# The sample group's mLSTM memory step: eight 8-token chunks per head become one 64-token chunk

### Which function is being tuned?

```python
def _mlstm_chunkwise(q, k, v, ig, lf, C0, n0, m0, chunk):
    ...
    def step(carry, xs):
        C, n, m = carry
        ...
        dmat = bcum[:, :, :, None] - bcum[:, :, None, :] + ih[:, :, None, :]
        dmat = jnp.where(causal, dmat, -jnp.inf)
        ...
        s = jnp.einsum('blhd,bshd->bhls', qc, kc) * w_intra
        num = jnp.einsum('bhls,bshe->blhe', s, vc) + jnp.einsum('bhl,bhed,blhd->blhe', w_inter, C, qc)
        den = jnp.sum(s, axis=-1) + w_inter * jnp.einsum('bhd,blhd->bhl', n, qc)
        den = jnp.maximum(jnp.abs(den), jnp.exp(-m_t))
        h = num / den.transpose(0, 2, 1)[..., None]
        ...
        C_new = a_prev[..., None, None] * C + jnp.einsum('bhs,bshe,bshd->bhed', ws, vc, kc)
        n_new = a_prev[..., None] * n + jnp.einsum('bhs,bshd->bhd', ws, kc)
        return (C_new, n_new, m_new), h
...
def _layer(x, c, conv_buf, C0, n0, m0, chunk, ...):
    ...
    x = x + 0.5 * g1 * _swiglu(h, w1_gate, w1_up, w1_down)
    u = _rmsnorm(x, norm_mix) * (1 + sc2) + sh2
    p = u @ w_in + b_in
    ...
    y, conv_new = _causal_dwconv(glu, conv_buf, w_dw, b_dw)
    ...
    hm, C, n, m = _mlstm_chunkwise(heads(q), heads(k), heads(v), ip, jax.nn.log_sigmoid(fp), C0, n0, m0, chunk)
    ...
    x = x + g2 * (z @ w_out)
    ...
    x = x + 0.5 * g3 * _swiglu(h, w2_gate, w2_up, w2_down)
```

### What does the change do?

The eight batches of a head become one chunk of 64 tokens, laid out on 128 partitions as four groups of 32: group j holds batches 2j and 2j+1 (e = 0 and 1) in its first 16 rows, the rest is zero. ScalarE writes these padded copies of q, k and v beside the usual eviction. The scores of all batches are one 128x128 product under a block-diagonal causal mask that GpSimd builds once. The read-out of the old memories is two pieces (e = 0, 1) of eight matmuls, each into its own group of 32 output rows (32 weight columns); the updates are eight pieces (e, pair of groups, feature half), each with two matmuls of 32 rows of weights, one into each bank. Four state tiles are loaded together per e. A head has 44 pieces instead of 64, two of them carried. The selection of a head's columns (a prelude on VectorE and a small matmul ahead of each section b) is made once for all heads, and the prompt's first chunk leaves out the read-out of the zero memory. The gated output now overwrites the v tiles instead of a tile of its own.

```diff
...
+            blocks = mask_s[:].rearrange("p (b t) -> p b t", t=TB)
+            pool.affine_select(out=blocks, in_=mask[:].rearrange("p (b t) -> p b t", t=TB), compare_op=ALU.is_ge, fill=MASKED,
+                               base=0, pattern=[[-TB, P // TB], [0, TB]], channel_multiplier=1).then_inc(tables, 1)
+            pool.wait_ge(tables, 6)
+            pool.affine_select(out=blocks, in_=blocks, compare_op=ALU.is_ge, fill=MASKED,
+                               base=TB - 1, pattern=[[TB, P // TB], [0, TB]], channel_multiplier=-1).then_inc(tables, 1)
...
             def load_state(h, b):
-                sp.wait_ge(st_out[b % 3], 16 * stores[b % 3]())
-                sp.dma_start(st[:, b % 3], st_dram(t_in["state"], h, b)).then_inc(st_in[b % 3], 16)
+                j = b // 2
+                if stores[j].n:
+                    sp.wait_ge(st_out[j], 16 * stores[j]())
+                sp.dma_start(st[:, j], t_in["state"][h, b]).then_inc(st_in[j], 16)
...
-CARRIED_AT = (0, 2, 6, 6)
+CARRIED_AT = (0, 6)
+QUADS = 4
...
+        q_pad = place("q_pad", [P, 2, 2, P], F32, r_s)
+        k_pad = place("k_pad", [P, 2, P], F32, r_s + 2048)
+        v_pad = place("v_pad", [P, 2, P], F32, r_s + 3072)
+        ktok_s = place("ktok_s", [P, HD], F32, r_s + 4096)
+        v_rows_s = place("v_rows_s", [P, 3, C1], F32, r_s + 5120)
+        vaug_s, vws_s = v_rows_s[:, 0, :], v_rows_s[:, 1:3, :]
+        dw_s = place("dw_s", [P, P], F32, r_s + 8224)
...
+            beside = {0: [("s", 0, 0)], 1: [("s", 0, 1), ("s", 0, 2), ("s", 1, 2)], 2: [("s", 2, 2), ("s", 3, 2)],
+                      4: [("s", 1, 1), ("s", 4, 2), ("s", 5, 2)], 5: [("s", 6, 2), ("s", 7, 2)], 6: [("s", 0, 3)]}
             out = []
             for i in range(NC):
-                out += [("p", i, 0)] + [("p", i - 1, 3)] * (i > 0) + [("p", i, 1), ("p", i, 2), ("s", i, 0)]
-                out += [("s", i - 1, 3)] * (i > 0) + [("s", i, 1), ("s", i, 2)]
-            return out + [("p", NC - 1, 3), ("s", NB - 1, 3)]
+                out += [("p", i, 0)] + [("p", i - 1, 3)] * (i > 0) + [("p", i, 1), ("p", i, 2)] + beside.get(i, [])
+            return out + [("p", NC - 1, 3)]
...
+        def pair_of(n):
+
+            return n // 4, 2 * ((n % 4) // 2), n % 2
...
+            def opening(h, kind, i):
...
+                    for e in range(2):
+                        for m in range(2):
+                            pe.matmul(bank_y[:, 0:P], k_of(m), q_pad[:, e, m, :], start=(e + m == 0), stop=(e + m == 2))
+                g = g_row[:, a:a + CH] if kind == "p" else g_pad[:]
+                pe.matmul(bank_y[:, P:2 * P], head_row[:, h, :], g, start=True, stop=False)
+                pe.matmul(bank_y[:, P:2 * P], ident[:], (mask if kind == "p" else mask_s)[:], start=False, stop=True).then_inc(y_full, 1)
+                pe.wait_ge(x_free, xu())
+                for n, src in enumerate((k_of(0), k_of(1), v_of(0), v_of(1))):
+                    last = pe.transpose(bank_x[:, n * P:(n + 1) * P], src, ident[:])
+                last.then_inc(x_full, 1)
...
+            def read_out(kind, i):
+                if kind == "p":
+                    a = i * CH
+                    pe.wait_ge(x_free, xu())
+                    if i:
+                        for m in range(2):
+                            last = pe.matmul(bank_x[:, 0:C1], qkvo[:, m, a:a + CH], c_cur[:, m, :], start=(m == 0), stop=(m == 1))
+                        last.then_inc(x_full, 1)
+                    pe.wait_ge(y_free, yu())
+                    pe.matmul(bank_y[:, 0:C1], dw[:], vaug[:], start=True, stop=True).then_inc(y_full, 1)
                     return
...
+                for j in range(QUADS):
+                    pe.wait_ge(st_in[j], 16 * sts[j].add())
+                pe.wait_ge(x_free, xu())
+                for m in range(2):
+                    for j in range(QUADS):
+                        q = slice(32 * j, 32 * j + 32)
+                        last = pe.matmul(bank_x[q, 0:C1], q_pad[:, i, m, q], st[:, j, m, :], start=(m == 0), stop=(m == 1))
+                last.then_inc(x_full, 1)
+                if i == 1:
+                    pe.wait_ge(y_free, yu())
+                    pe.matmul(bank_y[:, 0:C1], dw_s[:], vaug_s[:], start=True, stop=True).then_inc(y_full, 1)
+            def update(kind, i):
+                if kind == "p":
+                    parts = [(ktok[:, m * P:(m + 1) * P], vws[:]) for m in range(2)]
+                else:
+                    e, j0, m = pair_of(i)
+                    parts = [(ktok_s[32 * j:32 * j + 32, m * P:(m + 1) * P], vws_s[32 * j:32 * j + 32, e, :]) for j in (j0, j0 + 1)]
+                pe.wait_ge(x_free, xu())
+                pe.wait_ge(y_free, yu())
+                pe.matmul(bank_x[:, 0:C1], *parts[0], start=True, stop=True).then_inc(x_full, 1)
+                pe.matmul(bank_y[:, 0:C1], *parts[1], start=True, stop=True).then_inc(y_full, 1)
+            def closing(kind):
+                pe.wait_ge(x_free, xu())
+                pe.wait_ge(hs_ready, steps.add())
+                for m in range(2):
+                    last = pe.transpose(bank_x[:, m * P:(m + 1) * P], hs_of[kind][:, m * P:(m + 1) * P], ident[:])
+                last.then_inc(x_full, 1)
...
+                    samples = slots[:, s, 2, LP:LP + NB * TB]
+                    if j < 2:
+                        for e in range(2):
+                            act.activation(in_quads_of(e, q_pad[:, e, j, :]), quads_of(e, samples), ACT.Identity,
+                                           bias=bias_of(h, j), scale=HD ** -0.5)
+                    else:
+                        pad = (k_pad if j < 4 else v_pad)[:, j % 2, :]
+                        act.activation(in_quads(pad), quads(samples), ACT.Identity, bias=bias_of(h, j))
+                    if j == 4 and h:
+                        act.wait_ge(b_out, 16 * h)
...
+                    decay, ones_v, k_rows = (dw, vaug, ktok) if kind == "p" else (dw_s, vaug_s, ktok_s)
+                    act.wait_ge(y_full, yu())
+                    act.activation(decay[:], bank_y[:, P:2 * P], ACT.Exp, bias=c(0)).then_inc(d_ready, 1)
+                    act.wait_ge(x_full, xu())
+                    act.activation(ones_v[:, 0:HD], bank_x[:, HD:2 * HD], ACT.Copy)
+                    act.activation(k_rows[:], bank_x[:, 0:HD], ACT.Copy)
+                    if kind == "p":
+                        last = act.activation(vws[:, 0:HD], bank_x[:, HD:2 * HD], ACT.Copy, scale=c(3))
+                    else:
+                        for e in range(2):
+                            last = act.activation(vws_s[:, e, 0:HD], bank_x[:, HD:2 * HD], ACT.Copy, scale=c_s(e))
+                    last.then_inc(x_free, 1)
+                elif stage == 1 and kind == "p":
+                    if i:
+                        act.wait_ge(x_full, xu())
+                        act.activation(tin[:], bank_x[:, 0:C1], ACT.Copy, scale=c(1)).then_inc(x_free, 1)
                 elif stage == 1:
...
+                    act.wait_ge(x_full, xu())
+                    act.activation((hn_of["s"] if i == 0 else tin_s)[:], bank_x[:, 0:C1], ACT.Copy, scale=c(1)).then_inc(x_free, 1)
...
                 late = carried_at(h - 1)
+                if late:
+                    piece(h - 1, *late[0])
...
-                    if j < len(late):
-                        piece(h - 1, *late[j])
+                    if j == 1 and late:
+                        piece(h - 1, *late[1])
...
+                elif stage == 1 and i == 1:
+                    hn = hn_of["s"]
                     dve.drain()
...
+                    dve.wait_ge(y_full, yu())
+                    dve.wait_ge(x_free, xu())
+                    dve.tensor_tensor(hn[:], bank_y[:, 0:C1], hn[:], ALU.add).then_inc(y_free, 1)
                     dve.drain()
...
+                    dve.tensor_tensor(hn[:], hn[:], tin_s[:], ALU.add)
+                    denominator("s", c(2))
+                elif stage == 2 and kind == "p":
+                    if i == 0 and h:
+                        dve.wait_ge(c_out, 16 * h)
+                    for m, (bank, full, free, use) in enumerate(((bank_x, x_full, x_free, xu), (bank_y, y_full, y_free, yu))):
+                        dve.wait_ge(full, use())
+                        if i == 0:
+                            dve.tensor_copy(c_cur[:, m, :], bank[:, 0:C1]).then_inc(free, 1)
+                        else:
+                            stt(c_cur[:, m, :], c_cur[:, m, :], ap_all[:, h, i:i + 1], bank[:, 0:C1], ALU.mult, ALU.add).then_inc(free, 1)
+                    sums.add()
+                    normalise("ps" if i == 5 else "p")
                 elif stage == 2:
...
+                    e, j0, m = pair_of(i)
+                    for j, (bank, full, free, use) in enumerate(((bank_x, x_full, x_free, xu), (bank_y, y_full, y_free, yu)), j0):
+                        dve.wait_ge(full, use())
+                        ap = ap_all[:, h, NC + 2 * j + e:NC + 2 * j + e + 1]
```

(171 more changed lines are left out.)

175 lines of the change are left out of this document (71 added, 104 removed).

### What did one profiled run look like?

How to read it: one execution, slowest core, us unless ns; L and a number is a source line. 1 busy time by engine, 2 the same in 40 slices (tenths; PEclk the granted TensorE clock), 3 DMA queues, 4 the chain that set the end, 5 groups by cost and what they waited for, 6 DMA issues and landing times.

```text
span 3229.2 us, 44154 instructions
## 1 busy us (share of the span) xinstructions
PE 3063.0 (95%) x18140; PEld 2894.0 (90%) x18140; DVE 1598.4 (49%) x3025; ACT 688.0 (21%) x984; POOL 1.1 (0%) x9
## 2 busy tenths in 40 slices
PE   6999999999979999999999999999979999999995
PEld 4899999999969978978987897799879999999995
DVE  6233333333378845944954874574353333333435
ACT  3111111111141222223123223341121111111111
POOL 0000000000000000000000000000000000000000
PEclk8999999999989999999999999999989999999997
DMA  6312122212121122122121212322201111111111
GB/s 241 118 65 71 65 80 82 71 65 68 42 72 50 56 50 78 46 51 64 68 51 55 71 59 82 107 101 81 96 25 53 39 45 45 45 39 45 45 45 55
DMA packets 83126, 217.49 MB, mean 67 GB/s; under 512 B 28352, under 2 KB 28480, under 8 KB 82496
## 3 DMA queue, kind: packets, MB, share of 16 engines
q1 hardware_dynamic: 83000, 215.86, 20.6%
q10 hardware_dynamic: 8, 0.00, 0.0%
HBM read 184.03 MB, written 31.81 MB: 67 GB/s over the span
## 4 chain that ended last, share of the span: by engine, by line
PE 85%; DVE 9%; DVEq 2%; ACT 1%; issue 1%; DMA 1%; SPq 0%; ACTq 0%
PE slots L612 76%; DVE y L1187 3%; PE bank_x L810 2%; PE bank_x L802 1%; DVE w_lo L1182 1%; DVE work L1220 1%; PE bank_x L817 1%; DVE work L1229 1%; PE bank_x L675 1%; PE bank_y L814 1%; DVEq L1244 1%; PE bank_y L819 1%; PE bank_y L792 1%; PE bank_y L793 1%; PE slots L695 1%
## 5 line engine op out<-in xcount | busy, mean ns | idle before, releaser
L612 PE MATMUL slots<-u_hi,w_hi 128*128 128x364 f32 (+1 forms) x4032 | 926.2, 338 | 35.2 <-DVE w_lo L1182 15.8
L612 PE MATMUL slots<-u_hi,w_lo 128*128 128x364 f32 (+1 forms) x4032 | 896.5, 331 | 0.0
L612 PE MATMUL slots<-u_lo,w_hi 128*128 128x364 f32 (+1 forms) x4032 | 895.1, 330 | 0.0
L612 PEld LDWEIGHTS slots<-u_hi,w_hi 128*128 128x128 f32 x4032 | 695.0, 190 | 80.6 <-issue 72.6
L612 PEld LDWEIGHTS slots<-u_hi,w_lo 128*128 128x128 f32 x4032 | 703.3, 190 | 7.3 <-issue 7.0
L612 PEld LDWEIGHTS slots<-u_lo,w_hi 128*128 128x128 f32 x4032 | 704.5, 190 | 0.0
L1182 DVE TENSOR_TENSOR w_lo<-w_raw,w_hi 128x1024 fp32r<-128x1024 f32 x220 | 268.1, 1219 | 435.0 <-ACT w_hi L905 434.9
L905 ACT ACTIVATE w_hi<-w_raw 128x1024 fp32r<-128x1024 f32 x220 | 231.5, 1053 | 765.9 <-PE slots L612 765.9
L1187 DVE SCALAR_TENSOR_TENSOR y<-glu,dw_cur,y 128x1024 f32<-128x1024 f32 x240 | 307.5, 1281 | 10.2 <-issue 0.4
L1187 DVE SCALAR_TENSOR_TENSOR x<-slots,m_g,x 128x728 f32<-128x728 f32 x368 | 257.7, 742 | 0.0
L1285 DVE TENSOR_TENSOR work<-work,slots 128x1092 f32<-128x1092 f32 x44 | 56.9, 1292 | 400.0 <-PE slots L612 399.6
(11 more groups left out here) (226 smaller groups left out, 2027.2 us busy)
## 6 DMA issues: line engine op xcount, KB each, us to landing
w_raw<-w_units_dram SPq DMA_DIRECT2D x220, 512.0 KB, 3.6
ada<-ada_units_dram SPq DMA_DIRECT2D x64, 512.0 KB, 5.9
st<-state_dram SPq DMA_DIRECT2D x32, 257.0 KB, 4.0
C_s_out<-st SPq DMA_DIRECT2D x32, 257.0 KB, 4.2
x_keep<-x SPq DMA_DIRECT2D x1, 4368.0 KB, 12.7
ga_keep<-th SPq DMA_DIRECT2D x8, 546.0 KB, 5.5
gb_keep<-th SPq DMA_DIRECT2D x8, 546.0 KB, 5.6
th<-gb_keep SPq DMA_DIRECT2D x8, 546.0 KB, 4.7
```

Of the source, the lines that this page charges most:

```text
L612: last = pe.matmul(slots[:, s, g, 0:b - a], w_of(w), r[:, k, a:b], start=(k == 0 and q == 0), stop=(k == K - 1 and q == 2))
```

### What were the times without the change?

| | before |
|---|---|
| time, median of 3 runs | 3235.69 us (3234.54 to 3237.97) |
| profiled execution | 3231.21 us, span 3229.2 us |
| PE (TensorE) busy | 3063.0 us, 95% |
| PEld (weight load) busy | 2894.0 us, 90% |
| DVE (VectorE) busy | 1598.4 us, 49% |
| ACT (ScalarE) busy | 688.0 us, 21% |
| chain that ended last | PE 85%, DVE 9%, DVEq 2%; line L612 (projections) 76% |

### What happened to the run time?

The edit saved 4.9% of the run time.

The changed kernel takes 3075.68 us (median of 4 runs, 3074.49 to 3076.61) against 3235.6 us: the ratio is 0.9505, 95% interval 0.9488 to 0.9521. The direction was right and so was the main cause, the size was not.

A forecast was written before the change was run, and what follows sets the result against it. TensorE was taken to bound the kernel. About 100 us net from the sample step over four heads, 5 from small removals and 15 from waits made about 120 us, for a predicted 3112 us, range 3085 to 3142.

The forecast's parts named there:

- the main cause: Section b: eight batches at about 37 us per head give way to about 12; net 25 per head, 100 for four.
- TensorE bounds section b, and each piece lengthens the span: Section b of each head: pieces inserted between projection tiles lengthen the span one for one; TensorE holds 85% of the chain.
- the price of the new step: Per head: opening near 2.2 us, local product, closing near 0.7, read-outs about 3.7, updates 3.5 to 7; sum about 12.
- the edges of the old pieces: Projection tile behind an interruption by the old sample step runs slower: about 0.2 us more per 8-token batch.
- the waits: Sample closings amid convolution taps: most of 9.7 us goes, with smaller waits; fewer carried pieces, earlier closing: about 15 us.
- the prediction's own first row: Profile row for undisturbed projections: 93.66 us for 549 matmuls.
- the small removals: First chunk's read-out and the small selecting matmul go: about 5 us over four heads.
- eight batches of 4.4 us: Old sample step per head: transposes, closing, read-out, update, scores, mask, local product, some 4.4 us per batch.

### Why was the prediction too small?

**The main cause of the gain is that the samples' memory step needs far less TensorE time when eight batches are one chunk.** With the sample step left out the kernel before took 3039.0 us and the changed one 3022.0, so the step's price fell from 197 to 54 us: 143 of the 160 us that were gained. In the traces the sample matmuls alone went from 142.3 to 38.5 us over four heads. An 8-token batch had paid about as many instructions as a 128-token chunk (30 and 24 in the trace), eight times per head.

**Right: TensorE bounds section b, and each piece lengthens the span.** Without its sample step the kernel before became 197 us shorter, of which 142 are the matmuls of that step and 32 the projections beside them. The stretch of the four heads, where the step lies, became 159 us shorter with the change.

**Right in its total, by errors that cancel: the price of the new step.** The prediction gave it 12 us per head, for its instructions alone. They take 9.6 us per head, and the projections beside them, which the sum left out, 2.4 more. The prediction read that the column groups of the read-out overlap from the modulation matmuls (0.116 us per instruction) and gave the two read-outs 3.7 us; they take 2.0, at 1.01 / 16 = 0.063 us per instruction, which have 257 columns instead of 512. The row pairs of the updates, for which no row stood, overlap too: 0.64 us a pair where two full-weight ones take 0.86, though the projection tile behind a pair takes 0.2 us longer. The Trainium skill (TensorE: Matmul & The Clock Gate, Part 3: Packing small matmuls) tells of such concurrency and puts three column tiles at 2.38 times; here four reach, as an estimate, 3.4 times, if each instruction alone would take the 0.215 us of a full-weight one (0.43 us for two).

**Wrong: the edges of the old pieces.** The prediction charged 0.2 us per batch for the slower projection tile behind an interruption. But a batch had four pieces, not one, and each of them interrupts the projections. The chain of waits of the kernel before shows a tile behind one of them (an undisturbed one takes 1.49 us):

```profile
1447.64 1.69 PE slots L612 x9
```

From start to start, the projection matmul ahead of an old sample piece took 0.257 us instead of 0.166, and the first one behind it 0.27. The projections of the four heads, the same instructions in both kernels, went from 771.4 to 745.9 us; some 17 us of that are such edges and the rest is clock. Against the kernel without its sample step, and with the clock taken out, the projections beside the old step cost 24 us more, 0.75 us per batch where the prediction had 0.2. With a dead matmul put behind each projection tile of the changed kernel, weights of full 128x128 shape cost 0.23 us per tile and partial ones 0.39 to 0.56, so 0.16 to 0.33 us of an interruption belong to the change of the weights' shape. The net of sample instructions and edges is about 117 to 120 us, where the prediction said 100.

**Wrong: the waits, in size and in reason.** The prediction expected about 15 us back, because fewer pieces are carried amid the convolution taps and the sample closing comes earlier. TensorE's idle time in the four heads fell by 20.9 us, and the granted clock, which the prediction left out, gave back some 13 us more: 34.1 us at 1.2 GHz inside the heads before, 4.6 after, half of which is lost wherever matmuls run. The clock stood in the prediction's own first row: the 549 projections that it called undisturbed, 93.66 us, begin with 5.1 us at 1.2 GHz, and at the 0.166 us of a matmul at 2.4 GHz they would take 91.1. And the carrying is not the reason by itself: the old kernel with two carried pieces instead of four took 3246.5 us against 3236.1, with other waits in place of those of the sample closings. What goes with the idle time is the room between pieces. When the changed kernel's 42 pieces were packed into 36 projection tiles instead of 52, it took 3119.4 us, 44 more for the same work; its idle time in section b rose from 11 to 33 us, and 42.9 us at 1.2 GHz came back. Each piece needs the shared banks back from VectorE and ScalarE; with 0.81 pieces per tile the projections cover most of that, with 1.15 (the kernel before) or 1.17 they do not. That the kernel before lost its time for the same reason is argued from these densities; it was not tried with more room.

**Nearly right: the small removals.** The first chunk's read-out and the selecting matmuls were given 5 us; they come to about 5.5 us in the records once the clock is taken out. The two kernels without sample pieces lie 17 us apart; some 10 us of that are waits for split weights amid the taps, and which part of the change removes them stays open.

Put together, of the 159 us that the four heads became shorter: about 103 us of sample instructions, 17 of edges, 21 of idle time, 13 of clock, 5.5 of small removals. The prediction's 120 us were 93 of instructions (per head eight batches of 4.4 us less the 12 of the new step), 6 of edges, 15 of waits, none of clock and 5 of removals. Taken from the median before this gives 3116 us, from the profiled execution 3111; the prediction named 3112. So of the 40 us by which it fell short, the clock that it put at nothing is 13, the edges 11, the instructions 10 and the waits 6.

### What carries over to other kernels?

When small work is slotted between large matmuls, its price is its own instructions plus the edges of every interruption (here about 0.2 us in the projections for each piece with weights of partial shape), and, where the pieces share a bank, the stalls and the lower clock that came with crowding here. So merge small pieces before tuning their places, and count interruptions as well as instructions. To price a step that others wait on, leave it out of both kernels: the two differences say at once whether the gain lies in that step.

### What did the runs show of the hardware?

- Weights of partial shape (8x8, 128x32, 32x128) between full-weight matmuls cost 0.16 to 0.33 us more per interruption than full-weight ones with the same 64 columns. Of the three, 32 rows by 128 columns was the dearest.
- Four 32-column groups pass 16 float32 instructions of 257 columns in 1.01 us, and two 32-row groups into two banks take 0.64 us instead of 0.86; with the projection tile behind them it is 2.33 us against 2.36.
- Stalls scattered between projections (13 of them on the sample updates, 15.4 us in all, none over 2.1 us) were followed by stretches at 1.2 GHz, 42.9 us of the four heads' time, when the pieces were dense. In the changed kernel, where no wait from 1100 to 1900 us is over 0.9 us, the clock stayed at 2.4 GHz but for 4.6 us at the two ends of the heads. Not every stall was followed so: in the kernel before without its sample pieces three waits of 2.3 us for split weights, one in each of three heads, were followed by one stretch of 3.4 us at 1.2 GHz.
